# Output product through four half tiles of PSUM, reloads on SyncE's queue in a new order, four high parts on ScalarE, and an earlier request for the second quarter of the chunks

## The chip, the cores and the metric

The kernel runs on all eight cores of one Trainium2 chip, four on each die. Each core has its own copy of the program and its own slice of the output; there is no exchange between cores. The metric is the device time of the slowest core in microseconds, the median of several executions. Engines are named PE (TensorE), DVE (VectorE), ACT (ScalarE), POOL (GpSimd) and SP (SyncE, which here only issues transfers). PSUM is the memory in which TensorE accumulates: four tiles of 128x1024 fp32 values here, each of two half tiles of 512 columns.

## The reference, cut to what matters

Two transformer blocks run in turn on a sequence of 1024 positions and 1024 features. The first block has a token mixer (a gated short convolution beside an RWKV-7 recurrence with 8 heads of 64) and a channel mixer; the second has two attentions and a feed-forward stage. The change lies in the token mixer of the first block: in its recurrence, and in the product with `w_out` and the norm behind it.

```python
y = _wkv7(r4, d4, k4, v4, kk, a4)                   # recurrence over 1024 steps
y_b = _head_group_norm(y, lnx_w, lnx_b)             # mean and variance over each head
y_b = (y_b + bonus.reshape(b, t, RWKV_DIM)).astype(xn.dtype) * g
return jnp.einsum('bte,ed->btd', jnp.concatenate([y_a, y_b], axis=-1), w_out)
...
h = h + _rms_norm(mix, post_mix_g[l])
ffn = _channel_mixer(_rms_norm(h, pre_ffn_g[l]), ...)
```

## The kernel before, in words

**Layout.** Every core computes the first block for the whole prefix that it needs, padded to 1024 positions, and the second block for its own 128 positions. Activations lie with features on the 128 partitions and positions along the free dimension, in tiles `[P, n, T]`. A matrix product in fp32 is made of three passes: operands are split into a high part (rounded to fp32r) and a low part (the rest), and hi*hi, lo*hi and hi*lo are accumulated.

**Weights.** They come in units of 128x1024 values (0.5 MB), numbered through the whole first part of the kernel: `U_OUT1` is the first unit of the product with `w_out`, 16 units long; the feed-forward stage begins at `U_FFN1` = `U_OUT1` + 16. There are two slots. SP's loop (lines 555 to 567) waits until unit n-2 is split (`w_ready`) and loads unit n. The high part is made by POOL (L588) or, for the units listed in `ACT_HIGHS`, by ACT in `weight_high` (L2155); the low part is made by POOL always (L599). A unit's high part may be written once unit n-2 has been used (`w_used`). TensorE waits for `w_ready`. SP's queue and ACT's queue each issue their transfers in the order of the program; an engine that waits at a semaphore holds all that stands behind it.

**The recurrence.** It runs in 16 chunks of 64 positions, with two streams s of two head pairs each. In a chunk PE makes z (products with the state), DVE copies z, PE makes u from it, DVE copies u, and PE makes the new state and the output. Transposed operands and pair products of the next chunk stand beside them. kappa, beta and the pair matrix `w_all` were spilled to HBM before and come back in four quarters of four chunks each: `chunks_reload(g)` on SP. `keep_off(g)` (L1519, DVE) waits for quarter g and multiplies its part of `w_all` by a mask; `off_first`/`off_second` on PE use it two chunks ahead. In the DVE program `keep_off(g + 1)` stands at the head of chunks 1, 5 and 9, ahead of the copies of z (L1579). `first_reload` on SP asks for quarter 0, the first half of the convolution output, g2 (a weight for the gate products) once DVE has done its last mix, and then, after the u products of chunk 0, for quarter 1. Between the steps of a chunk PE fills in output products of the convolution half (L837, 24 matmuls in chunk 1, then 6 and 6) and gate products (L855). Their results are spilled to HBM: `o_scr` (L2217), `gate_scr` (L2259).

**The norm over heads.** Its first half (positions 0 to 511) is worked into chunks 9 to 14. The second half follows behind chunk 15: means on PE (L873), `centre` on DVE (L1529), `squares` on ACT (L2237), variances on PE (L877), `factors` on ACT (Ln L2244 and Exp L2247, with a table load ahead of each), four steps `head_norm` on DVE for each of four tiles (L1538, L1540, and L1544 twice, which need the reloaded `bon` and `gate`), `normed_hi` on ACT (L2251) and `normed_lo` on DVE (L1335).

**The output product.** The recurrence half of `w_out` is multiplied here (L980), 8 tiles of the output for each of two halves b of the positions, 12 matmuls of 128x512 a tile, one weight unit (`U_OUT1 + 8` onward) for two tiles. Tile m of half b goes to `ps[m % 2][:, HALVES[b]]`, so each half has two places, and tile m waits until DVE has added tile m-2 (`summed`, L1611) to `o1`, the reloaded convolution half. `OUT_SUMS` says how many sums DVE makes between its normalisations: none ahead of the first tile's, one behind it, two behind the others, the rest at the end. ACT issues in this order: bon and gate (`halves_in(1)`, L2233), the first half of `o1`, then, behind the squares, its second half (both L2309, 2 MB each), and behind the last `normed_hi` the eight tiles of x (`h`, L2316). Then `half_norms` follows: squares on ACT, their sums on PE (L967), the root, residuals (L1635, L1640) and low parts (L1336) on DVE, and the first products of the feed-forward stage (L1027).

The feed-forward stage (600 to 1340 us of the span) and the second block are not touched.

The names that the change and the prediction's steps touch: `ACT_HIGHS` (L135), `chunks_reload` (L521), `first_reload` (L531), the unit loop of SP (L555), `keep_off` (L1514), `summed` (L1607), `factors` (L2239), `normed_hi` (L2249), the reloads on ACT (L2302 to L2316).

Of the kernel before, what the change touches and what calls it, by code (L numbers as in the profile page):

```python
# [27 lines left out]
ALU = mybir.AluOpType  # L28
# [104 lines left out]

INVERSE_HIGHS = range(CONV1 + 6, UNITS_IN1)
ACT_HIGHS = (0, 1) + tuple(INVERSE_HIGHS) + tuple(range(U_FFN1 + 2, U_IN2))  # L135

# [41 lines left out]
def build_program(nc, x_in, p_in, weights, params, consts, dists, w2_in, a2_in, g2_in, eye_in, own_w, gain_in, out):  # L178
    ctx = ExitStack()
    with ctx:  # L180
# [318 lines left out]

        def in1_bank(n):  # L500

            return ps[0 if n == 2 else 2 + n % 2]
# [6 lines left out]
        def _(sp):  # L509
# [21 lines left out]
            def first_reload():  # L531
# [6 lines left out]
                conv_half(0)  # L538
                sp.wait_ge(*d_sh.at(14, "mix"))
                sp.dma_start(g2[:], g2_in).then_inc(g2_in_sem, 16)  # L540
                sp.wait_ge(*p_r.at(0, "u", 1))
                chunks_reload(1)
# [12 lines left out]
            for i in range(1, UNITS // 2):  # L555
                for s in range(2):
# [8 lines left out]
                    if 2 * i + s == U_OUT1 + 6:  # L565
                        chunks_reload(3)
                        sp.dma_start(dist[:], dists).then_inc(dist_in, 16)

# [46 lines left out]
        def _(pe):  # L615
# [353 lines left out]
            for b in range(2):  # L969

                for m in range(KT):
                    n = U_OUT1 + KT + b * KT // 2 + m // 2
                    pe.wait_ge(w_ready, n + 1)
                    if m > 1:
                        pe.wait_ge(*d_o1.at(KT * b + m - 2, "add"))
                    for k in range(NP):
                        if m == 0:
                            pe.wait_ge(*d_gl.at(NP * b + k, "lo"))
                        for j, (w, x) in enumerate(((w_hi, m1_hi), (w_hi, m1_lo), (w_lo, m1_hi))):
                            ins = mm(ps[m % 2][:, HALVES[b]], w[n % 2][:, NP * (m % 2) + k, :], x[:, k, HALVES[b]],  # L980
# [337 lines left out]
        def _(dve):  # L1318
# [253 lines left out]
            for c in range(NCH):  # L1572
                if c and c % (NCH // GR) == 1 and c < NCH - NCH // GR:
                    keep_off(c // (NCH // GR) + 1)

# [23 lines left out]
                if c + 1 < NCH:  # L1599
                    masked_pairs(c + 1, 1)  # L1600
                gn_slot(c, 4)
# [5 lines left out]
            def summed(b, m):  # L1607
# [3 lines left out]
                V.tensor_tensor(o1[:, m, HALVES[b]], o1[:, m, HALVES[b]], ps[m % 2][:, HALVES[b]], ALU.add).then_inc(*d_o1.inc("add"))  # L1611
# [385 lines left out]
        def _(act):  # L1997
# [152 lines left out]
            act.wait_ge(a_zero, 1)  # L2150
            def weight_high(n):
# [150 lines left out]
            for b in range(2):  # L2302
                act.wait_ge(o_out[b], 16 * KT)
            act.wait_ge(*d_gl.at(NP - 1, "lo"))
            for b in range(2):
                if b:
                    for i in range(NP):
                        squares(1, i)
                act.dma_start(o1[:, :, HALVES[b]], o_scr[:, :, HALVES[b]].rearrange("m p t -> p m t")).then_inc(o_in[b], 16)  # L2309
            factors(1, range(NP))  # L2310
            for i in range(NP):
                normed_hi(1, i)

            act.wait_ge(*d_gl.at(2 * NP - 1, "lo"))
            for m in range(KT):
                act.dma_start(h[:, m, :], x_in[m]).then_inc(x_ld[m], 16)  # L2316
# [395 lines left out]
```

## Time and profile before

| what | value |
|---|---|
| median of 3 runs | 1776.04 us (1775.81 to 1777.44) |
| the profiled execution's own time | 1791.91 us |
| its span on the slowest core (core 2) | 1789.8 us |
| spans of all cores | 1761.0 to 1789.8 us |
| PE busy | 1706.2 us, 95% of the span |
| DVE busy | 1039.0 us, 58% |
| ACT busy | 540.8 us, 30% |
| POOL busy | 425.6 us, 24% |

All rows below are of core 2, the slowest of the profiled execution, where nothing else is said. Times are in us from the start of its span, durations of single instructions in the page's groups in ns. A timeline row gives start, duration, engine, line, operation, output<-input and, in brackets, how long the engine had been idle and what released it. The chain of waits follows the instruction that ended last back to what released it; a share of the chain is time that nothing else could have hidden. PEld is the weight load of TensorE, PEclk the granted share of TensorE's full clock.

### The profile page before, as it was taken

What the parts mean: (1) busy time and instruction counts of PE and PEld (TensorE: products, weight loads), DVE (VectorE), ACT (ScalarE), POOL (GpSimd) and SP (SyncE); (2) the same over time, 40 slices, a digit from 0 to 9 for tenths busy, and PEclk for the clock granted to TensorE, in tenths of its full rate; (3) what the DMA queues carried; (4) which work ended last, traced back from release to release, by engine and by line L of the source; (5) the groups of instructions that cost most, each with busy time, mean ns of one, the idle gap of its engine ahead of it and who ended that gap; (6) DMA issues with size and microseconds to landing.
All of it is one profiled execution on the core that took longest, in us unless ns stands there. A gap on an engine that the chain in (4) does not pass through costs nothing.

```text
span 1789.8 us, 24663 instructions; the slowest of 8 cores (1761.0 to 1789.8 us)
## 1 busy us (share of the span) xinstructions
PE 1706.2 (95%) x10670; PEld 1318.4 (74%) x10670; DVE 1039.0 (58%) x1099; ACT 540.8 (30%) x705; POOL 425.6 (24%) x170
## 2 busy tenths in 40 slices
PE   7999999969897999999999999999999899999998
PEld 5777788857675658888888888888887477666675
DVE  5566789523355477575575575575575653233784
ACT  5443311223352352111111111111111650033674
POOL 2443332322323502222222222222221244100000
PEclk9999999989998888899999999999999999999999
DMA  6123343443416501111111111111111012493893
GB/s 190 37 89 100 94 154 106 130 126 124 124 62 188 153 12 48 48 47 48 47 48 48 47 48 49 54 48 51 47 48 36 24 37 81 123 341 115 294 332 126
DMA packets 77594, 175.61 MB, mean 98 GB/s; under 512 B 26408, under 2 KB 32936, under 8 KB 77488
## 3 DMA queue, kind: packets, MB, share of 16 engines
q1 hardware_dynamic: 43312, 137.44, 24.1%
q10 hardware_dynamic: 34176, 36.61, 6.7%
q8 instruction: 84, 1.38, 0.3%
q14 instruction: 22, 0.18, 0.0%
HBM read 154.07 MB, written 19.92 MB: 97 GB/s over the span
## 4 chain that ended last, share of the span: by engine, by line
PE 86%; DVE 5%; DMA 4%; ACT 2%; issue 1%; POOL 1%; SPq 0%; ACTq 0%; DVEq 0%; POOLq 0%
PE ps L626 41%; PE ps L1010 12%; PE ps L1080 4%; PE ps L1251 4%; PE ps L837 3%; PE ps L741 2%; PE ps L967 2%; PE ps L1027 2%; PE ps L1113 2%; PE ps L1127 2%; PE ps L980 2%; PE ps L648 1%; PE ps L683 1%; DMA o<-o_scr 1%; PE ps L1046 1%
## 5 line engine op out<-in xcount | busy, mean ns | idle before, releaser
L599 POOL TENSOR_TENSOR w_lo<-w_raw,w_hi 128x1024 fp32r<-128x1024 f32 x118 | 297.7, 2523 | 653.8 <-ACT w_hi L2155 650.2
L626 PE MATMUL ps<-u_hi,w_hi 128*128 128x512 f32 x1072 | 339.5, 398 | 12.2 <-DVE w_lo L1335 10.7
L626 PE MATMUL ps<-u_lo,w_hi 128*128 128x512 f32 x1072 | 333.9, 393 | 0.0
L626 PE MATMUL ps<-u_hi,w_lo 128*128 128x512 f32 x1072 | 333.5, 393 | 0.0
L626 PEld LDWEIGHTS ps<-u_hi,w_hi 128*128 128x128 f32 x1072 | 203.4, 190 | 60.4 <-DVE w_lo L1335 10.7
L626 PEld LDWEIGHTS ps<-u_lo,w_hi 128*128 128x128 f32 x1072 | 203.9, 190 | 42.7
L626 PEld LDWEIGHTS ps<-u_hi,w_lo 128*128 128x128 f32 x1072 | 203.9, 190 | 42.7
L588 POOL TENSOR_TENSOR w_hi<-w_raw,cst 128x1024 fp32r<-128x1024 f32 x46 | 118.9, 2585 | 426.2 <-PE ps L626 147.7
L2155 ACT ACTIVATE w_hi<-w_raw 128x1024 fp32r<-128x1024 f32 x72 | 76.2, 1058 | 341.3 <-PE ps L626 248.7
L1699 DVE TENSOR_TENSOR o<-o,ps 128x1024 f32<-128x1024 f32 x72 | 87.6, 1217 | 45.5 <-PE ps L1010 45.0
L1010 PE MATMUL ps<-f_hi,w_hi 128*128 128x512 f32 x320 | 100.8, 396 | 0.1
L1010 PE MATMUL ps<-f_lo,w_hi 128*128 128x512 f32 x320 | 99.9, 394 | 0.0
L1010 PE MATMUL ps<-f_hi,w_lo 128*128 128x512 f32 x320 | 99.8, 394 | 0.0
L1704 DVE TENSOR_TENSOR fpg<-ps,rs 128x1024 f32<-128x1024 f32 x22 | 27.0, 1226 | 103.0 <-PE ps L626 102.9
L1335 DVE TENSOR_TENSOR own_lo<-ring,own_hi 128x1024 fp32r<-128x1024 f32 x64 | 75.2, 1221 | 15.4 <-ACT own_hi L2474 13.6
L1708 DVE TENSOR_TENSOR fpu<-ps,rs 128x1024 f32<-128x1024 f32 x22 | 27.0, 1226 | 87.6 <-PE ps L626 87.6
L2375 ACT ACTIVATE f_hi<-sq 128x1024 fp32r<-128x1024 f32 x21 | 22.3, 1061 | 177.0 <-DVE sq L1750 177.0
L1010 PEld LDWEIGHTS ps<-f_hi,w_hi 128*128 128x128 f32 x320 | 60.4, 191 | 15.6 <-DVE o L1699 3.5
L1010 PEld LDWEIGHTS ps<-f_lo,w_hi 128*128 128x128 f32 x320 | 61.1, 191 | 12.8
L1010 PEld LDWEIGHTS ps<-f_hi,w_lo 128*128 128x128 f32 x320 | 61.0, 191 | 12.8
L2474 ACT ACTIVATE own_hi<-ring 128x1024 fp32r<-128x1024 f32 x64 | 65.8, 1056 | 14.3 <-PE ps L1251 14.3
L1679 DVE TENSOR_SCALAR sums<-fpg,par 128x1024 f32<-128x1024 f32 x22 | 63.3, 2879 | 0.8
(365 smaller groups left out, 2909.8 us busy)
## 6 DMA issues: line engine op xcount, KB each, us to landing
w_raw<-weights SPq DMA_DIRECT2D x120, 512.0 KB, 3.7
ring<-own_weights SPq DMA_DIRECT2D x114, 512.0 KB, 11.4
x<-xT SPq DMA_DIRECT2D x8, 512.0 KB, 12.3
o_scr<-o_st ACTq DMA_DIRECT2D x16, 256.0 KB, 2.8
o<-o_scr ACTq DMA_DIRECT2D x2, 2048.0 KB, 21.2
h<-xT ACTq DMA_DIRECT2D x8, 512.0 KB, 9.3
bon_scr<-q ACTq DMA_DIRECT2D x4, 512.0 KB, 2.7
kap_scr<-k_st ACTq DMA_DIRECT2D x4, 512.0 KB, 2.8
```

The lines of the kernel that those rows point to most:

```text
L588: return nc.gpsimd.tensor_tensor(dst, src, ones, ALU.mult)
L599: nc.gpsimd.tensor_tensor(w_lo[s][:], w_raw[s][:], w_hi[s][:].bitcast(F32), ALU.subtract).then_inc(w_ready, 1)
L626: ins = mm(acc[:, c], w[s][:, k, :], x[:, c], start=start and j == 0, stop=stop and j == 2)
L837: ins = mm(ps[1][:, HT:], w[n % 2][:, NP * (j % 2) + k, :], x[b][:, k, :], start=k + q == 0, stop=k == NP - 1 and q == 2)
L1010: ins = mm(ps[2 + m % 2][:, c], w[u % 2][:, 4 * t + g, :], x[:, b, c], start=t + q == 0, stop=t == 1 and q == 2)
L1080: ins = mm(ps[j % 2][:, c], w[n % 2][:, k, :], x[:, k, c], start=k == 0 and q == 0, stop=k == KT - 1 and q == 2)
L1251: ins = mm(acc[:, c], x[:, k, :], w[:, c], start=first and k + j == 0, stop=last and k == KT - 1 and j == 2)
L1335: return V.tensor_tensor(dst, src, hi.bitcast(F32), ALU.subtract)
L1679: V.tensor_scalar(dst[:], src[:, 2:], par[:, bass.ds(tile_ + fc + 4 * NF1, 1)], par[:, bass.ds(tile_ + PAR["ffn_conv_b"], 1)], ALU.mult, A ...
L1699: V.tensor_tensor(o1[:, m, :], o1[:, m, :], ps[2 + m % 2][:], ALU.add).then_inc(*d_fa.inc(f"add{m}"))
L2155: A(w_hi[n % 2][:], w_raw[n % 2][:], ACT.Copy).then_inc(*a_wh.inc("hi"))
L2474: A(own_hi[n % HB][:], ring[n % RING][:], ACT.Copy).then_inc(*a_wh.inc("hi"))
```

## The change

The second quarter: `chunks_reload(1)` on SP now waits for the z products of chunk 0 (stream 0) in place of the u products (stream 1), and stands ahead of the wait for DVE's last mix and of the load of g2. `keep_off(g + 1)` moves from the head of chunks 1, 5 and 9 to their end, behind the masked pairs of the next chunk.

The output product: tile m of a half goes to one of four half tiles, `ps[m % 2]` with the half chosen by `m % 4 // 2`, in both halves b; it waits for the sum four tiles before, counted through both halves. The two reloads of `o1` and the eight of x move from ACT to SP: `sums_reload(0)` behind the load of unit `U_OUT1 + 10`, `sums_reload(1)` behind `U_OUT1 + 12`, `x_reload` behind `U_OUT1 + 15`. ACT runs a tiny Ln (`next_table`, on one column) behind the squares. The high parts of units `U_OUT1 + 10` to `+ 13` are made by ACT: the first behind the factors, the second behind two `normed_hi`, the last two behind the other two `normed_hi`.

```diff
--- before.py
+++ after.py
@@ -131,8 +131,9 @@
 UNITS = U_IN2 + UNITS_IN2
 assert UNITS % 2 == 0
 
+OUT1_HIGHS = range(U_OUT1 + KT + 2, U_OUT1 + KT + 6)
 INVERSE_HIGHS = range(CONV1 + 6, UNITS_IN1)
-ACT_HIGHS = (0, 1) + tuple(INVERSE_HIGHS) + tuple(range(U_FFN1 + 2, U_IN2))
+ACT_HIGHS = (0, 1) + tuple(INVERSE_HIGHS) + tuple(OUT1_HIGHS) + tuple(range(U_FFN1 + 2, U_IN2))
 
 
 PAR = {}
@@ -497,6 +498,10 @@
 
         LAST_TILES = (ps[2], ps[3], ps[0], ps[1])
 
+        def out1_bank(m):
+
+            return ps[m % 2][:, HALVES[m % 4 // 2]]
+
         def in1_bank(n):
 
             return ps[0 if n == 2 else 2 + n % 2]
@@ -536,10 +541,22 @@
                 chunks_reload(0)
                 sp.wait_ge(w_used, UNITS_IN1)
                 conv_half(0)
+                sp.wait_ge(*p_r.at(0, "z", 0))
+                chunks_reload(1)
                 sp.wait_ge(*d_sh.at(14, "mix"))
                 sp.dma_start(g2[:], g2_in).then_inc(g2_in_sem, 16)
-                sp.wait_ge(*p_r.at(0, "u", 1))
-                chunks_reload(1)
+
+            def sums_reload(b):
+
+                for q in range(2):
+                    sp.wait_ge(o_out[q], 16 * KT)
+                sp.wait_ge(*d_gl.at(NP - 1, "lo"))
+                sp.dma_start(o1[:, :, HALVES[b]], o_scr[:, :, HALVES[b]].rearrange("m p t -> p m t")).then_inc(o_in[b], 16)
+
+            def x_reload():
+                sp.wait_ge(*d_gl.at(2 * NP - 1, "lo"))
+                for m in range(KT):
+                    sp.dma_start(h[:, m, :], x_in[m]).then_inc(x_ld[m], 16)
 
             sp.dma_start(par[:], params).then_inc(par_in, 16)
             for m in range(KT):
@@ -565,6 +582,10 @@
                     if 2 * i + s == U_OUT1 + 6:
                         chunks_reload(3)
                         sp.dma_start(dist[:], dists).then_inc(dist_in, 16)
+                    if 2 * i + s in (U_OUT1 + KT + 2, U_OUT1 + KT + 4):
+                        sums_reload((2 * i + s - U_OUT1 - KT - 2) // 2)
+                    if 2 * i + s == U_OUT1 + KT + 7:
+                        x_reload()
 
             for n in range(OWN_UNITS):
                 if n == 0:
@@ -971,13 +992,13 @@
                 for m in range(KT):
                     n = U_OUT1 + KT + b * KT // 2 + m // 2
                     pe.wait_ge(w_ready, n + 1)
-                    if m > 1:
-                        pe.wait_ge(*d_o1.at(KT * b + m - 2, "add"))
+                    if KT * b + m > 3:
+                        pe.wait_ge(*d_o1.at(KT * b + m - 4, "add"))
                     for k in range(NP):
                         if m == 0:
                             pe.wait_ge(*d_gl.at(NP * b + k, "lo"))
                         for j, (w, x) in enumerate(((w_hi, m1_hi), (w_hi, m1_lo), (w_lo, m1_hi))):
-                            ins = mm(ps[m % 2][:, HALVES[b]], w[n % 2][:, NP * (m % 2) + k, :], x[:, k, HALVES[b]],
+                            ins = mm(out1_bank(m), w[n % 2][:, NP * (m % 2) + k, :], x[:, k, HALVES[b]],
                                      start=k + j == 0, stop=k == NP - 1 and j == 2)
                     ins.then_inc(*((w_used, 1) if m % 2 else p_o1.inc("m")))
                     if b and m < NP:
@@ -1570,9 +1591,6 @@
                 masked_pairs(0, s)
             dve.wait_ge(*d_ri.at(0, "s"))
             for c in range(NCH):
-                if c and c % (NCH // GR) == 1 and c < NCH - NCH // GR:
-                    keep_off(c // (NCH // GR) + 1)
-
                 def copied(name, q, dst):
                     for s in range(2):
                         dve.wait_ge(*p_r.at(c, name, s))
@@ -1598,6 +1616,8 @@
                 gn_slot(c, 3)
                 if c + 1 < NCH:
                     masked_pairs(c + 1, 1)
+                if c and c % (NCH // GR) == 1 and c < NCH - NCH // GR:
+                    keep_off(c // (NCH // GR) + 1)
                 gn_slot(c, 4)
 
 
@@ -1608,7 +1628,7 @@
 
                 dve.wait_ge(o_in[b], 16)
                 dve.wait_ge(*((w_used, U_OUT1 + KT + b * KT // 2 + m // 2 + 1) if m % 2 else p_o1.at((KT * b + m) // 2, "m")))
-                V.tensor_tensor(o1[:, m, HALVES[b]], o1[:, m, HALVES[b]], ps[m % 2][:, HALVES[b]], ALU.add).then_inc(*d_o1.inc("add"))
+                V.tensor_tensor(o1[:, m, HALVES[b]], o1[:, m, HALVES[b]], out1_bank(m), ALU.add).then_inc(*d_o1.inc("add"))
 
             for m in range(OUT_SUMS[NP]):
                 summed(0, m)
@@ -2148,6 +2168,9 @@
               ACT.Copy, scale=0.0).then_inc(a_zero, 1)
             blocks_in(1)
             act.wait_ge(a_zero, 1)
+            def next_table():
+                A(derived[:, 31:32], pcol("rms_eps"), ACT.Ln)
+
             def weight_high(n):
 
                 act.wait_ge(w_landed[n % 2], 16 * (n // 2) + 16)
@@ -2299,21 +2322,19 @@
 
 
             halves_in(1)
-            for b in range(2):
-                act.wait_ge(o_out[b], 16 * KT)
-            act.wait_ge(*d_gl.at(NP - 1, "lo"))
-            for b in range(2):
-                if b:
-                    for i in range(NP):
-                        squares(1, i)
-                act.dma_start(o1[:, :, HALVES[b]], o_scr[:, :, HALVES[b]].rearrange("m p t -> p m t")).then_inc(o_in[b], 16)
+            for i in range(NP):
+                squares(1, i)
+            next_table()
             factors(1, range(NP))
-            for i in range(NP):
+            weight_high(OUT1_HIGHS[0])
+            normed_hi(1, 0)
+            normed_hi(1, 1)
+            weight_high(OUT1_HIGHS[1])
+            for i in (2, 3):
                 normed_hi(1, i)
-
-            act.wait_ge(*d_gl.at(2 * NP - 1, "lo"))
-            for m in range(KT):
-                act.dma_start(h[:, m, :], x_in[m]).then_inc(x_ld[m], 16)
+            for n in OUT1_HIGHS[2:]:
+                weight_high(n)
+
             def half_square(q, b, m):
                 i = KT * (2 * q + b) + m
                 if i > 3:
```

## Rows read from the trace of the kernel before

**Rows 1.** The page, part 4: share of the chain by engine
```profile
PE 86%; DVE 5%; DMA 4%; ACT 2%; issue 1%; POOL 1%; SPq 0%; ACTq 0%; DVEq 0%; POOLq 0%
```

**Rows 2.** Waits of 350 to 380 us: who waited for whom, us, times, longest
```profile
DVE w_all L1519 <- DMA w_all<-wall_scr: 11.3, 1, 11.3
PEld ps L760 <- DVE z_m L1579: 10.5, 1, 10.5
```

**Rows 3.** Timeline of PE in the output product; in brackets the idle time before
```profile
564.10 0.76 PE L980 MATMUL ps<-m_hi,w_hi 128*128 128x512 f32 x1 [8.10 <-DVE o L1611]
...
576.18 0.47 PE L980 MATMUL ps<-m_hi,w_hi 128*128 128x512 f32 x1 [1.54 <-DVE o L1611]
...
585.84 0.76 PE L980 MATMUL ps<-m_hi,w_hi 128*128 128x512 f32 x1 [3.95 <-DVE o L1611]
...
592.95 1.88 PE L967 MATMUL ps<-sq,cst 128*128 128x512 f32 x4
```

**Rows 4.** Chain of waits in order of time: start, us, what
```profile
363.88 9.92 DMA w_all<-wall_scr
378.13 3.32 PE ps L855 x4
...
409.16 1.72 PE ps L855 x4
...
545.45 17.79 DMA o<-o_scr
...
884.15 43.52 PE ps L626 x192
```

**Rows 5.** Timeline of SP's queue
```profile
360.61 0.35 SPq L540 DMA_DIRECT2D g<-g2p  x1
```

**Rows 6.** Timelines of DVE, ACT and POOL in chunks 0 and 1
```profile
354.42 0.29 DVE L1579 COPY z_m<-ps 128x128 f32<-128x128 f32 x1 [2.58 <-PE ps L741]
...
365.13 1.04 ACT L2179 ACTIVATE sg<-sg 128x1024 f32<-128x1024 f32 x1
...
365.30 4.50 POOL L609 TENSOR_TENSOR ya_lo<-ya_raw,ya_hi 128x2048 fp32r<-128x2048 f32 x1 [12.17 <-ACT ya_hi L2212]
```

**Rows 7.** Waits of 350 to 380 us on core 5
```profile
PEld ps L760 <- DVE z_m L1579: 7.6, 1, 7.6
```

**Rows 8.** Timeline of ACT around the output product
```profile
552.12 1.28 ACT L2244 ACT_TABLE_LOAD   x1 [3.78 <-issue]
...
586.92 4.69 ACTq L2316 DMA_DIRECT2D h<-xT  x8
```

**Rows 9.** Timeline of DVE around the output product
```profile
557.82 1.23 DVE L1538 TENSOR_TENSOR gn_t<-gn_t 128x512 f32<-128x512 f32 x1 [11.33 <-ACT gn_t L2247]
...
563.87 0.68 DVE L1538 TENSOR_TENSOR gn_t<-gn_t 128x512 f32<-128x512 f32 x1
...
566.51 0.68 DVE L1335 TENSOR_TENSOR m_lo<-gn_t,m_hi 128x512 fp32r<-128x512 f32 x1
...
572.55 2.89 DVE L1335 TENSOR_TENSOR m_lo<-gn_t,m_hi 128x512 fp32r<-128x512 f32 x1
```

**Rows 10.** Reload of gate (two transfers): time to landing
```profile
DMA to landing us min/median/max: 10.5/11.9/13.2
```

**Rows 11.** The page, part 5: high parts on POOL and on ACT
```profile
L588 POOL TENSOR_TENSOR w_hi<-w_raw,cst 128x1024 fp32r<-128x1024 f32 x46 | 118.9, 2585 | 426.2 <-PE ps L626 147.7
L2155 ACT ACTIVATE w_hi<-w_raw 128x1024 fp32r<-128x1024 f32 x72 | 76.2, 1058 | 341.3 <-PE ps L626 248.7
```

**Rows 12.** Stretch of 600 to 780 us on cores 2 and 5: busy by engine, clock, DMA
```profile
600.00:780.00 180.00, 178.12 (x632) 134.09 (x631) 112.26 (x102) 56.18 (x71) 43.50 (x18) 0.84 0.15 46
...
600.00:780.00 180.00, 173.64 (x708) 131.91 (x707) 123.48 (x111) 59.93 (x74) 44.67 (x19) 1.00 0.15 47
```

**Rows 13.** Cores: span, mean granted clock
```profile
core 2: 1789.8 us, clock 0.969
...
core 5: 1770.9 us, clock 0.985
```

## The prediction

> **What bounds the kernel now.** I read the chain of waits first. TensorE holds 86% of it [rows 1], so only time in which TensorE waits or runs at a low clock is to be had. The list of waits for the two stretches that the diff touches then shows two such places. The first is in chunk 1 of the recurrence: VectorE waits 11.3 us for the second quarter of w_all, because `keep_off(1)` stands ahead of the copies of z, and TensorE waits 10.5 us for that copy [rows 2]. The second is the output product L980: TensorE waits 8.10, 1.54 and 3.95 us for sums of VectorE, 13.6 us together [rows 3]. The reader should also see what follows such idle time. After the first, four gate products take 3.32 us that take 1.72 us two chunks later [rows 4]. In the second, at the full spacing of 0.227 us a matmul (192 in 43.52 us [rows 4]), the 36 from 564.10 to 574.64 should need 8.2 us and took 10.5, and the 24 from 585.84 to 592.95 should need 5.4 and took 7.1 [rows 3]: 4.0 us lost after the idle time beside the 13.6 us of it.
>
> **Part 1, the second quarter.** SP asks for it at 361 us, since it stands behind g2, whose issue at 360.61 waited for VectorE's mix [rows 5]; its last piece lands at 373.80 [rows 4]. The change hangs it on TensorE's first z products, which are over when VectorE copies z at 354.42 [rows 6], and puts g2 behind it. So the four transfers are issued 6.5 us sooner and without the 0.5 MB of g2 ahead: with the old 12.8 us they land at 367.2, without g2's share (0.5 of 2 MB) nearer 364. `keep_off(1)` now stands at the end of chunk 1. Counted with the old durations and without the wait, that is at 371, so the load has 4 us or more to spare, and the multiplication (1.2 us) lies beside TensorE's 24 fill products. TensorE's wait goes: 10.3 to 10.5 us. The clock it lost goes too: 1.6 us on the gate products and, by estimate from the u products beside them, 0.5 us. Sum 12.4 us. What is late next: the gate products want g2 and the second sigmoid at 367.4; g2 is issued at 360.6 as before and then behind w_all, so it is there at about 366 to 367, the sigmoid at 366.2 [rows 6]. The fill products want ya_lo at 370.6; POOL ends it at 369.8 [rows 6]. Both just fit, with about 0.5 and 0.8 us to spare. Other cores lose less in the same wait, core 5 only 7.6 us [rows 7], so the part is worth 7.6 to 12.4 us; I take 12.4, the core of the profile. The `keep_off` of quarters 3 and 4 also move by one chunk; their data is there long before, each is 1.2 us of VectorE beside fill products, and I price them at nothing (2.4 us if TensorE came to wait for both).
>
> **Part 2, the output product.** Step by step on the times of the trace, as if part 1 had not moved them.
> ScalarE. The issue of the second o1 reload held it for 3.78 us before the table load at 552.12 [rows 8]. That issue goes to SP, and the table of Ln is loaded right after the squares. The factors come 3.6 us sooner, and VectorE's first normalisation, which waited for them until 557.82 [rows 9], can start at 554.2.
> The loads. It then needs bon and gate. The last of gate lands 13.2 us after its issue, at 557.9 [rows 10], and the first half of o1, behind it on ScalarE's queue, 17.79 us after 545.45, at 563.24 [rows 4]. With o1 on SP the bytes are the same, only the weight unit U_OUT1+11 (0.5 of 4.5 MB, some 2 us) now comes behind it. So o1 lands near 561.7 if the engines move bytes all that time, as I take them to. VectorE's two last steps of the first normalisation (1.4 us) and gate at 557.9 stay ahead of that. First sum at 561.8, done 562.6: 1.4 us sooner. The page "DMA: Bandwidth & Descriptors" of the Trainium skill (section "Issuing engines are not separate DMA queues") says that transfers started by different engines run on the same 16 DMA engines and interleave, which only saves issue time. By it gate would be slowed to about 560.4 and the first sum would come at 561.9, 0.1 us off the other count.
> TensorE. Four half tiles let tiles 2 and 3 of the first half run at once: from 555.8 to 561.3. The 8.10 us of waiting becomes 1.5, and the fall of the clock behind it should go. Tile 4 runs 562.8 to 565.5.
> VectorE. Its order is unchanged: a normalisation (2.64 us, 563.87 to 566.51), a lo, then sums [rows 9]. Each VectorE operation that meets a running POOL operation is held until that ends: the lo at 572.55, with a w_hi on POOL, took 2.89 us, the one at 566.51, with none, 0.68 [rows 9]. Four w_hi of some 2.59 us leave POOL; on ScalarE one takes 1.06 us [rows 11]. Four w_lo stay. Second normalisation to 565.2, sum 1 done 566.5, sum 2 567.1; third (held 2.2 us by POOL's w_lo of U_OUT1+11, 567.1 to 569.6) to 572.0, sum 3 done 573.2; fourth to 576.5, its lo held by the w_lo of U_OUT1+12 until 581.2.
> TensorE again. Tile 5 waits for sum 1: 566.6 to 569.3. Tile 6 waits for its weights (w_lo ends 569.6): 569.8 to 572.5. Tile 7: 573.3 to 576.1. Tile 0 of the second half wants U_OUT1+12: ScalarE makes its w_hi only behind the last `normed_hi`, at 577.2, and POOL's w_lo ends at 580.8. So TensorE starts at 581.0, and after this gap of 4.9 us I count 1.8 us of low clock, as after the one of 3.95. The tile ends at 585.6, in place of 592.95 [rows 3]. Gain 7.4 us. Behind it nothing is new: sums, squares and POOL's splits follow TensorE as before. The eight reloads of x leave ScalarE (4.69 us [rows 8]) and are issued by SP at about 584, 3 us sooner than now and 18 us before the first residual wants them; the next load behind them on SP is wanted 10 us later. I price them at nothing, at 2 us if a weight unit comes late. Bounds of part 2: nothing, if the late weights and held operations refill all gaps, and 17.6 us if all idle time and low clock goes (13.6 + 4.0).
>
> **Sum.** 12.4 + 7.4 = 19.8 us. The profiled execution took 1791.9 us, so it would take 1772.1. The timed median is 1776.0; the difference is the low clock of cores 2 and 3 behind 600 us, which most runs do not show, so I take 19.8 from the median: 1756.2.
>
> **Rivals.**
> A. Only the chunk wait goes. The sums queue up behind VectorE's normalisations and POOL's splits, so that the second half starts as late as now. For it: sum 1 stands behind a whole normalisation whatever PSUM allows, and the w_hi of U_OUT1+12 and +13 queue behind `normed_hi` on ScalarE. Against: three of four splits get shorter. 1776.0 - 12.4 = 1763.6, or 1768.4 with the 7.6 us of core 5.
> B. All of the idle time in part 2 goes too: 1776.0 - 12.4 - 17.6 = 1746.0. Against it stand the 4.9 us computed above.
> C. Slower. Place: the feed-forward stage, 600 to 1340 us. Mechanism: with less idle time ahead, the granted clock falls in it and stays low. Cores 2 and 3 had this in the profile: core 2 shows 0.84 from 600 to 780 us where core 5 shows 1.00 [rows 12], and its span is 18.9 us longer [rows 13], 0.105 us for each of those 180 us. Held over 740 us it would cost 78 us: 1756.2 + 78 = 1834. It decides once the slowest core has 190 us more of it than now, since 190 times 0.105 is the gain. Against: core 5 stayed at 1.00 (2.4 GHz), and its span is within 6 us of the timed median. The Trainium skill, in "TensorE: Matmul & The Clock Gate" ("What's actually happening" and the caveats behind "Seeing it yourself"), says that the clock goes to 13/16 once three cores of a die run dense matmuls. By that rule the whole stage would already run at 13/16 on every core, and the trace of core 5 disagrees.
> D. The early request does not act, because something else holds the quarter or g2 arrives late (it shares the queue now): then TensorE waits at the gate products. Each us there is lost whole; at 5 us, the uncontended landing of g2 told twice, the total is 1761.
>
> **How the numbers follow.** Forecast (both parts, 1751 to 1761) 0.55; A with D 0.24; B 0.09; some low clock as in the profiled run but in the timed ones, eating most of the gain (1770 to 1779), 0.08; C 0.04. The range from 1746 to 1768 holds B's end, the forecast and A, and leaves out the last two and the tails. No change (within 0.2%, 3.6 us, about what a measurement here can tell) comes from the 0.08: 0.04. Slower by more: C and 0.01 of the rest, 0.04. Faster 0.92.
>
> **What would show it.** In the profile after: VectorE's wait for w_all gone and TensorE's wait for z_m gone, w_all asked for at about 354.5; the four gate products of chunk 1 at 1.7 us; no wait over 1 us for g2 or ya_lo there. L980 waiting for sums under 5 us in all, its first three waits now short, and one new wait of 4 to 5 us for POOL's w_lo at the head of the second half; POOL's w_hi groups down from 46 to 42 and ScalarE's up from 72 to 76; the second half's first tile ends near 573, 19 to 20 us sooner. The forecast is wrong if TensorE waits at chunk 1 for another transfer, if the first sum is not at least 13 us sooner, or if the granted clock behind 600 us is below 1.00 on the slowest core in most runs.

## The result and the profile after

The change makes the kernel 0.61% faster: ratio 0.9939 [0.9924, 0.9954] to the kernel before, 10.8 us of 1776 (8.2 to 13.5) where 19.8 were forecast. The undisturbed executions took 1765.92 to 1768.71 us; in the other three, one of them the profiled one, the four cores of die 1 ran at a granted clock of 0.84 to 0.87, so everything below reads cores 0 to 3 of that profile:

```profile
core 0: 1755.8 us, clock 0.986
core 1: 1762.4 us, clock 0.986
core 2: 1757.4 us, clock 0.986
core 3: 1760.6 us, clock 0.987
core 4: 1921.7 us, clock 0.860
```

**Chunks.** SP's queue on core 1, timeline (start, duration, engine, line, operation). The quarter is asked for at 355.1, g2 behind it at 361.3, as forecast:

```profile
355.11 0.36 SPq L531 DMA_DIRECT2D kap_r<-kap_scr  x1
355.52 0.51 SPq L531 DMA_DIRECT2D bet<-bet_scr  x1
356.06 1.24 SPq L533 DMA_DIRECT2D w_all<-wall_scr  x2
361.33 0.35 SPq L547 DMA_DIRECT2D g<-g2p  x1
```

VectorE's wait for w_all and TensorE's for z_m [rows 2] are gone. In their place TensorE stands still in chunk 0 with no releaser. Its timeline on core 1, rows with idle time before them:

```profile
360.08 0.27 PE L762 MATMUL ps<-turns 64*64 64x64 f32 x2 [0.57 <-ACT f_m L2218]
364.55 0.37 PE L762 MATMUL ps<-u_m,turns 64*64 64x64 f32 x2 [2.85 <-issue]
```

The same stretch in windows of 3 us (length, then busy time of PE, PEld, DVE, ACT, POOL, then the granted clock, DMA share, GB/s):

```profile
357.00:360.00 3.00, 2.52 (x78) 2.38 (x72) 1.23 (x4) 1.75 (x4) 0.00 (x0) 0.88 0.90 248
360.00:363.00 3.00, 1.61 (x65) 1.40 (x65) 1.50 (x3) 0.39 (x2) 0.00 (x0) 1.00 0.97 245
363.00:366.00 3.00, 1.45 (x37) 1.33 (x39) 0.51 (x3) 0.00 (x0) 0.00 (x0) 0.76 1.04 254
366.00:369.00 3.00, 1.79 (x61) 1.69 (x60) 0.79 (x3) 2.36 (x6) 0.00 (x0) 0.50 0.77 310
369.00:372.00 3.00, 3.00 (x83) 2.81 (x80) 0.72 (x3) 2.60 (x4) 2.14 (x1) 0.60 0.00 0
```

The reader should see three things together: the DMA engines are full from 357 to 366, TensorE has 1.4 to 1.6 us of work in 3, and behind that its clock is granted at 0.50 (1.2 GHz), from 364.6 to 371.4. Cores 0, 2 and 3 show the same, with 3.0, 4.5 and 3.9 us of such idle time. It is called "issue" in the rows: the profile shows nothing that the engine waited for.

A table of the steps between VectorE's copies of z (the start of each chunk), mean of the eight cores of one profile each (of cores 0 to 3 for the changed kernel), in us, serves for all runs below. The four runs whose chunk part is that of the kernel before (e2, e3, e4, e9) show how far one profile can be trusted: they give 33.0 to 34.2, 24.2 to 25.2, 18.9 to 19.0, 33.3 to 34.0 and 176.1 to 178.5.

| kernel | chunks 0, 1 | 2, 3 | 4, 5 | 6 to 8 | chunk 0 to 15 |
|---|---|---|---|---|---|
| before | 33.8 | 24.1 | 18.9 | 32.9 | 176.4 |
| changed | 29.0 | 24.5 | 19.1 | 34.6 | 173.7 |
| chunks only | 28.8 | 24.5 | 19.0 | 34.6 | 173.7 |
| probe | 33.7 | 24.9 | 18.8 | 36.3 | 180.7 |
| quarter behind first | 23.1 | 24.1 | 19.2 | 33.5 | 166.7 |
| in pieces | 23.7 | 20.7 | 21.4 | 33.4 | 166.0 |
| short trains | 24.7 | 20.8 | 20.1 | 31.4 | 163.7 |
| g2 first | 23.2 | 21.0 | 19.6 | 30.8 | 161.0 |
| request alone | 23.7 | 24.4 | 18.9 | 33.2 | 167.0 |

**Output product.** From its first matmul to the first residual of VectorE core 0 takes 60.4 us (541.00 to 601.44), 67.1 before (543.36 to 610.44): 6.7 us gained. What it waits for in core 0, timeline:

```profile
555.00 0.47 PE L1001 MATMUL ps<-m_hi,w_hi 128*128 128x512 f32 x1 [2.51 <-DVE o L1631]
572.98 0.61 PE L1001 MATMUL ps<-m_hi,w_hi 128*128 128x512 f32 x1 [4.75 <-POOL w_lo L620]
```

Three waits for sums, 13.6 us on the core of [rows 3], are one of 2.5 and one of 4.75 for POOL. The making of high parts on the same core (line, operation, count, busy us, mean ns), 72 on ScalarE and 46 on POOL before [rows 11]:

```profile
L2178 ACT ACTIVATE w_hi<-w_raw 128x1024 fp32r<-128x1024 f32 x76 | 80.3, 1058 | 328.9 <-PE ps L647 238.0
L609 POOL TENSOR_TENSOR w_hi<-w_raw,cst 128x1024 fp32r<-128x1024 f32 x42 | 108.8, 2590 | 389.0 <-PE ps L647 147.3
```

The feed-forward stage keeps its clock. Window of core 0 (columns as above), against the 0.84 and 1.00 of [rows 12]:

```profile
600.00:780.00 180.00, 173.63 (x714) 133.09 (x713) 132.36 (x116) 55.64 (x68) 40.87 (x17) 1.00 0.13 41
```

### The profile page after: what moved, and what is told of

It reads as the page before. It is cut to its first block, busy times and chain, and to the rows that moved or that the text cites. A ratio compares the mean times of both kernels' runs of the same rounds, so it can differ in the third digit from the quotient of the medians.

```text
span 1921.7 us, 24668 instructions; the slowest of 8 cores (1755.8 to 1921.7 us)
## 1 busy us (share of the span) xinstructions
PE 1860.0 (97%) x10670; PEld 1447.0 (75%) x10670; DVE 1036.7 (54%) x1099; ACT 544.9 (28%) x710; POOL 415.0 (22%) x166
## 4 chain that ended last, share of the span: by engine, by line
PE 90%; DVE 4%; ACT 2%; DMA 2%; issue 1%; POOL 1%; ACTq 0%; SPq 0%; DVEq 0%; POOLq 0%
PE ps L647 43%; PE ps L1031 13%; PE ps L1101 4%; PE ps L1272 3%; PE ps L858 3%; PE ps L1134 3%; PE ps L762 2%; PE ps L988 2%; PE ps L1048 2%; PE ps L1148 2%; PE ps L669 2%; PE ps L1001 2%; PE ps L704 1%; PE ps L795 1%; PE ps L1067 1%
## 5 line engine op out<-in xcount | busy, mean ns | idle before, releaser
L647 PE MATMUL ps<-u_hi,w_hi 128*128 128x512 f32 x1072 | 375.7, 435 | 12.1 <-DVE w_lo L1356 11.2
L647 PE MATMUL ps<-u_lo,w_hi 128*128 128x512 f32 x1072 | 368.6, 429 | 0.0
L647 PE MATMUL ps<-u_hi,w_lo 128*128 128x512 f32 x1072 | 368.5, 429 | 0.0
L647 PEld LDWEIGHTS ps<-u_hi,w_hi 128*128 128x128 f32 x1072 | 230.2, 215 | 66.4 <-DVE w_lo L1356 11.5
L647 PEld LDWEIGHTS ps<-u_lo,w_hi 128*128 128x128 f32 x1072 | 230.8, 215 | 47.1
L647 PEld LDWEIGHTS ps<-u_hi,w_lo 128*128 128x128 f32 x1072 | 230.6, 215 | 47.0
L609 POOL TENSOR_TENSOR w_hi<-w_raw,cst 128x1024 fp32r<-128x1024 f32 x42 | 103.3, 2459 | 453.9 <-PE ps L647 188.2
L1031 PE MATMUL ps<-f_hi,w_hi 128*128 128x512 f32 x320 | 109.0, 425 | 0.0
L1031 PE MATMUL ps<-f_lo,w_hi 128*128 128x512 f32 x320 | 108.8, 424 | 0.0
L1031 PE MATMUL ps<-f_hi,w_lo 128*128 128x512 f32 x320 | 108.7, 424 | 0.0
L1031 PEld LDWEIGHTS ps<-f_hi,w_hi 128*128 128x128 f32 x320 | 67.7, 212 | 14.6 <-DVE o L1719 0.9
## 6 DMA issues: line engine op xcount, KB each, us to landing
ring<-own_weights SPq DMA_DIRECT2D x114, 512.0 KB, 10.3
x<-xT SPq DMA_DIRECT2D x8, 512.0 KB, 12.9
```

The lines of the kernel that those rows point to most:

```text
L609: return nc.gpsimd.tensor_tensor(dst, src, ones, ALU.mult)
L647: ins = mm(acc[:, c], w[s][:, k, :], x[:, c], start=start and j == 0, stop=stop and j == 2)
L1031: ins = mm(ps[2 + m % 2][:, c], w[u % 2][:, 4 * t + g, :], x[:, b, c], start=t + q == 0, stop=t == 1 and q == 2)
```

## The experiments

Ratios are to the kernel before, on the chip of the run, with 95% intervals. Theory F: TensorE's instructions come through the 16 DMA engines and wait behind the data of the quarter. Rival S: such a stall is due at this place whatever passes. Rival L: the loss against the forecast is in the output part. Every kernel computes the whole reference; the "probe" also copies data that nothing reads.

**1. The two parts apart.** Chunks only (e1): the kernel before with

```diff
+                sp.wait_ge(*p_r.at(0, "z", 0))
+                chunks_reload(1)
                 sp.wait_ge(*d_sh.at(14, "mix"))
                 sp.dma_start(g2[:], g2_in).then_inc(g2_in_sem, 16)
-                sp.wait_ge(*p_r.at(0, "u", 1))
-                chunks_reload(1)
...
+                    keep_off(c // (NCH // GR) + 1)
```

and `keep_off` gone from the head of the chunk. Output only (e2) is the rest of the change.

> The kernel before with the chunk part alone: the second quarter asked for behind the z products of chunk 0, keep_off at the end of its chunk. Theory F (instruction fetch): TensorE's new idle time labelled issue (1.5 to 3.3 us in chunk 0, up to 2.6 us in chunk 1) comes with the quarter's transfers, so the part is worth 2 to 6 us, near 4, ratio 0.9966 to 0.9989. The prediction's working (all waiting and low clock goes): 7.6 to 12.4 us, ratio 0.993 to 0.9957. Rival L (the part gave its full gain and something in the output part took it back): the same 7.6 to 12.4 us here.

> The kernel before with the output part alone: four half tiles, reloads on SP, four high parts on ScalarE. Theory F: this part gives what the prediction counted, 6 to 8 us (7.4 predicted, 6.6 to 6.7 read between the start of the output product and the first residual on cores 0 and 1 of the changed kernel), ratio 0.9955 to 0.9966. Rival L: 0 to 3 us, ratio 0.998 to 1.000.

Measured: 0.9968 [0.9957, 0.998], 5.7 us, and 0.9952 [0.9937, 0.9968], 8.5 us. The loss against the forecast is in part 1 (12.4 forecast), not in part 2 (7.4 forecast). The two add up to 14.2 us where the whole change gave 10.8; with intervals of 2 to 3 us on each of the three, that does not speak for or against an interaction.

**2. Whose instructions are late.** Chunks only has the longest idle time, on core 4:

```profile
358.28 0.27 PE L741 MATMUL ps<-turns 64*64 64x64 f32 x2 [0.57 <-ACT f_m L2194]
365.16 0.37 PE L741 MATMUL ps<-u_m,turns 64*64 64x64 f32 x2 [5.27 <-issue]
```

The profile lists a DMA queue q8 of kind instruction, packets of 16 KB. The queues of that core from 354 to 362 (packets, MB, share of the 16 engines):

```profile
q1 hardware_dynamic: 1371, 1.36, 69.7%
```

and from 362 to 363:

```profile
q1 hardware_dynamic: 164, 0.21, 109.6%
q8 instruction: 1, 0.02, 8.2%
```

The kernel before, same core, 354 to 362:

```profile
q1 hardware_dynamic: 216, 0.59, 23.7%
q8 instruction: 2, 0.03, 1.8%
```

While 1.4 MB of data pass, no instruction packet does; before, two did. The packets of this core start at 353.5 and then at 362.1; the idle time began at 359.9 and ended 3.0 us behind the start of the late packet. Between the two packets TensorE ran 225 matmuls and 225 weight loads, and in the 3 us behind the late one nothing (columns as above):

```profile
353.50:362.10 8.60, 5.55 (x225) 5.22 (x225) 3.02 (x7) 3.18 (x9) 0.04 (x1) 0.93 0.67 163
362.10:365.10 3.00, 0.00 (x0) 0.00 (x0) 0.00 (x0) 0.00 (x0) 0.00 (x0) 0.50 1.05 195
```

The changed kernel's core 1 shows packets at 353.0 and 361.5, the idle time ending at 364.55; before they stood at 352.4, 355.9 and 360.7, without idle time.

Two counts say more than these examples. Over the whole kernel before, core 4:

```profile
PE 1683.1 (95%) x10670; PEld 1301.7 (74%) x10670; DVE 1037.5 (59%) x1099; ACT 540.7 (31%) x705; POOL 425.3 (24%) x170
q8 instruction: 84, 1.38, 0.3%
```

TensorE has 21340 instructions, 254 for each of the 84 packets; VectorE, ScalarE and GpSimd together have 1974, 24 for each. So the packets of q8 are, by their number, TensorE's. And in the nine kernels of the table (cores 0 to 3 of the changed one), from 350 to 530 us, TensorE has 167 idle times of 1 us or more without a releaser: every one ends 2.2 to 3.5 us behind the start of the last q8 packet. Of all moments from 354 to 460 us, taken on cores 0 to 3 of the changed kernel and of chunks only, 22% lie that far behind one.

**3. A transfer and nothing else (e6).** Before, with 1.5 MB copied from one place of HBM to another behind the z products of chunk 5, where the kernel before had no idle time of this kind from 425 to 438 us on any core:

```diff
+                        sp.wait_ge(*p_r.at(5, "z", 0))
+                        sp.dma_start(probe_scr, weights[0:3]).then_inc(probe_in, 16)
```

> The kernel before with one more transfer on SP's queue: 1.5 MB of weights copied from HBM to HBM, issued behind the z products of chunk 5, where TensorE shows no issue idle time over 0.5 us; nothing waits for it but the end of the kernel. Theory F: TensorE shows new issue idle time of 1 to 4 us within the 10 us behind that request, and the kernel is 1 to 5 us slower. Rival S, or a theory in which the idle time comes from writes into SBUF: no new idle time there, within 1 us.

Measured 1.0004 [0.998, 1.0028], so between 4 us faster and 5 us slower; the mean span of the cores is 1770.7 us against 1769.4. The time can't tell the theory's 1 to 5 us from nothing. The trace tells more. Core 2, timeline and windows of the probe:

```profile
439.93 0.37 PE L746 MATMUL ps<-s_m,kap_r 64*64 64x64 f32 x2 [4.53 <-issue]
```

```profile
434.00:437.00 3.00, 1.40 (x70) 1.26 (x61) 0.29 (x1) 0.86 (x2) 2.92 (x2) 1.00 0.18 58
437.00:440.00 3.00, 0.07 (x5) 0.07 (x7) 0.00 (x0) 0.00 (x0) 1.65 (x1) 0.83 0.79 308
440.00:443.00 3.00, 3.00 (x72) 3.00 (x73) 0.58 (x2) 0.83 (x3) 0.00 (x0) 0.50 0.08 13
```

and the kernel before on that core:

```profile
434.00:437.00 3.00, 3.00 (x113) 2.90 (x110) 0.99 (x4) 1.32 (x4) 2.92 (x2) 1.00 0.03 5
437.00:440.00 3.00, 3.00 (x94) 2.39 (x94) 0.64 (x2) 0.28 (x1) 0.90 (x1) 1.00 0.59 159
440.00:443.00 3.00, 3.00 (x83) 2.35 (x75) 1.16 (x4) 1.94 (x6) 0.00 (x0) 1.00 1.05 397
```

The instruction packets of core 2 start at 426.9 and 437.7 with the probe, at 425.6, 431.1 and 435.1 without it. The two steps of chunks 5 and 6 took 22.2 us in place of 18.9, and the idle time without a releaser from 425 to 460 is 4.4 us a core in place of 2.2 (means of the cores). A transfer that nobody waits for makes this idle time: the trace bears theory F out, and what falls is that such a stall was due there anyway. In the time of the whole kernel 3.2 us is near the bound of the measurement, and it did not show.

**4. The quarter somewhere else (e5).** The changed kernel with

```diff
                 chunks_reload(0)
+                chunks_reload(1)
                 sp.wait_ge(w_used, UNITS_IN1)
                 conv_half(0)
-                sp.wait_ge(*p_r.at(0, "z", 0))
-                chunks_reload(1)
```

> The changed kernel, but the second quarter is asked for directly behind the first, near 338 us, while TensorE still runs the long matmuls of the last two input units; the convolution half and g2 come behind it. Theory F: its transfers are over near 350 us, before the streams of small matmuls of chunks 0 and 1, so the issue idle time there goes, and with it the fall of the clock: 3 to 8 us faster than the changed kernel, 14 to 19 us faster than the kernel before, ratio 0.989 to 0.992. Rival S (the idle time at that place belongs to the program, a fetch that is due there anyhow and was hidden in the wait before): it stays at 1.5 to 3.3 us, and the kernel is within 1 us of the changed one.

Measured 0.9903 [0.9884, 0.9921], 17.2 us, 6.4 more than the change. Chunks 0 and 1 take 23.1 us, 10.7 less than before. On the mean of the cores that is nearly all there was: TensorE's wait for z_m was 7.4 to 10.8 us long before, 8.9 in the mean, and with the 2.1 us of clock of the forecast that makes 11.0. It comes once the quarter, asked for at 340, travels ahead of chunk 0 (354) and not inside it. Window of core 0, where the changed kernel had 1.61 of 3 us busy:

```profile
357.00:360.00 3.00, 2.53 (x112) 2.27 (x112) 2.46 (x7) 0.77 (x4) 0.00 (x0) 1.00 0.16 29
```

**5. How long the train is (e7, e8, e10).** On top of run 4, quarters 3 and 4 in three requests each, behind z of chunks 2, 3, 4 and of 4, 5, 6 (e7):

```diff
-                        chunks_reload(2)
+                        chunks_reload(2, (2, 3, 4))
...
+                        chunks_reload(3, (4, 5, 6))
                         conv_half(1)
```

> The changed kernel with the second quarter requested right behind the first (as in the run that took 17 us off the kernel before), and the third and the fourth quarter not in one piece but in three each: 0.5 MB of kap behind the z products of chunk 2, 0.5 MB of bet behind those of chunk 3, 0.5 MB of w_all behind those of chunk 4; and for the fourth quarter behind chunks 4, 5 and 6, ahead of the second half of ya. My theory (the instruction fetch of TensorE stands in the DMA engines behind a long train of data): a train of 0.5 MB ends within 2 us, and the fetch is late by less than it has to spare; the idle time without a releaser at 390 us and at 430 us (2.6 and 2.5 us a core in the run it builds on) falls under 1 us each, the granted clock does not fall there, and the kernel is 6 to 9 us faster than that run: ratio to before 0.985 to 0.987. Rival, the stalls are due at this place whatever the DMA engines do: the idle time stays, ratio 0.990. Rival, each piece delays a fetch by itself, so three small stalls take the place of one: ratio 0.988 to 0.992, idle time without a releaser spread over chunks 2 to 6.

The 6 to 9 us of my theory did not come. The second rival was nearer, 0.9899 [0.9883, 0.9915], but not by its mechanism. Where kap, bet and w_all were apart, chunks 2 and 3 fell from 24.1 to 20.7 us. Where a weight unit, w_all, kap and bet (2 MB) came within 10 us, chunk 5 rose to 11.7, and 2 MB with ya kept the last stall: the gain was given back later. (That the 2 MB are the reason is read from the order of the requests; the next run tests it.) So the pieces were laid out to keep any 4 us to 1 MB, and two weight units went ahead of g2 (e8):

```diff
+                        chunks_reload(2, (None, (3, "z"), (3, "s")))
+                        sp.wait_ge(*p_r.at(4, "z", 0))
+                        kap_reload(3)
...
+                        chunks_reload(3, (False, (5, "z"), (5, "s")))
                         conv_half(1)
+                        sp.wait_ge(*p_r.at(7, "z", 0))
```

> The last run (quarters in pieces) with the pieces laid out again so that no more than 1 MB is asked for within any 4 us of the chunks: in that run the idle time without a releaser at chunk 3 fell from 2.5 to 0.3 us, but a new one of 1.2 to 2.6 us stood at 410 us, where w_all, a weight unit, kap and bet (2 MB) were asked for between 397 and 406, and the one at 430 stayed, where w_all, ya and a weight unit (2 MB) came together. Here bet and w_all of quarter 3 go behind z and s of chunk 3, kap of quarter 4 behind z of chunk 4, its bet and w_all behind z and s of chunk 5, ya's second half where it was, the weight unit behind it only after z of chunk 7; and the two weight units that stood behind g2 go ahead of it. Theory (a fetch of instructions waits behind the train of data ahead of it): both stalls fall under 1 us a core, steps of 9.5 to 10 us a chunk from chunk 3 to chunk 7 and about 10 for chunk 7 to 8, so 4 to 6 us faster than the last run: ratio to before 0.9865 to 0.988. Rival (the stall comes somewhere in any case, once per quarter): ratio 0.990 as in the last two runs. Rival (a weight unit is late now): a wait of the gate jobs for POOL's low part, ratio 0.991 or above.

Measured 0.9881 [0.9856, 0.9905]. Idle time without a releaser from 425 to 460 fell from 2.3 to 0.3 us a core, chunks 2 to 8 from 75.5 to 72.2 us. The mean of the cores' spans is 21.6 us below before on its chip, 18.7 in run e7: some 3 us more, where 4 to 6 were expected. Chunks 0 and 1 took 1.0 us longer, by my reading for the two units. With g2 back ahead of them (e10):

> The run with short trains, with one thing undone: g2 stands again ahead of the two weight units on SyncE's queue. In that run the trains of the third and fourth quarter were short and the idle time without a releaser there was down from 2.3 to 0.3 us, but the first two chunks took 24.7 us in place of 23.7 and 23.1, with 2.1 us of such idle time, because the two weight units now ran between 347 and 356, behind the second quarter and ya, in one train of more than 3 MB. Theory: with them behind g2 again the first two chunks take 23.1 to 23.8 us and all else stays, 0.5 to 1.5 us faster than the run with short trains, mean of the cores' spans 1747 to 1748. Rival, the difference is scatter of the cores: no change, within 0.5 us.

Chunks 0 and 1 are back at 23.2 us and the 15 steps at 161.0, the fewest of all; 0.9888 [0.9871, 0.9906] on another, slower chip (before 1787.7 us there) can't be told from e8. Both are the fastest versions here, 20 to 21 us below before.

**6. One request alone (e11).** The kernel before with `chunks_reload(1)` behind `chunks_reload(0)` and nothing else.

> The kernel before with one thing changed: the second quarter is requested right behind the first, so that it lands before chunk 0 begins. The masking of each later quarter stays at the head of its chunk, the output part as before. Theory: the wait and the clock behind it go (chunks 0 and 1 took 34.8 us, 23.1 with the request there and the masking moved), the masking of 1.2 us at the head of chunks 1, 5 and 9 stands ahead of VectorE's copies and may cost TensorE up to 1.2 us each: 8 to 11.5 us faster than before, ratio 0.9935 to 0.9955. Rival, moving the masking is what pays: within 5 us of before, ratio over 0.997.

Measured 0.9953 [0.9938, 0.9968]: 8.4 us from one moved request, where part 1 gave 5.7; the intervals overlap, but the chunks take 167.0 us against 173.7. They took 166.7 in run 4, so moving `keep_off` is worth nothing that can be seen once the quarter is early.

**7. The pieces of part 2.** Half tiles alone (e3), reloads and table alone (e4), and part 2 without the half tiles (e9). The edit of e3, which e9 leaves out:

```diff
-                    if m > 1:
-                        pe.wait_ge(*d_o1.at(KT * b + m - 2, "add"))
+                    if KT * b + m > 3:
+                        pe.wait_ge(*d_o1.at(KT * b + m - 4, "add"))
...
-                            ins = mm(ps[m % 2][:, HALVES[b]], ...
+                            ins = mm(out1_bank(m), ...
```

> The kernel before with nothing but the four half tiles of PSUM. The whole output part gained 8.5 us in its own run. My theory: with four half tiles the first wait for a sum (8.1 us) shortens to about 2, since two more tiles fit ahead of the first sum, but the sums themselves still come when they did (o1 lands at the same time, POOL still makes the high parts), so what is gained at the head is partly waited for again behind it: 2 to 5 us faster than before, ratio 0.9972 to 0.9989. Rival, the banks are the whole of it: 8 us or more faster, ratio 0.9955 or below. Rival, sums alone set the end: within 1 us of before.

> The kernel before with the sums' and the x reloads issued by SyncE and the table of Ln asked for ahead of the factors; two tiles of PSUM used as before, no high part moved to ScalarE. The prediction priced this at: factors 3.6 us sooner, first sum 1.4 us sooner. TensorE's first wait hangs on that first sum, so 1 to 3 us faster than before (ratio 0.9983 to 0.9994). Rival, the order of the reloads is the whole of it: 7 us or more faster. Rival, worth nothing since POOL's splits set the second half: within 1 us of before. With the four half tiles alone at x and this at y, 8.5 - x - y is what the four high parts on ScalarE and the joining of the three give.

> The output part of the change without the four half tiles: reloads by SyncE and four high parts on ScalarE, two tiles of PSUM as before. The four half tiles alone cost 7 us; there POOL's splits for the tiles that TensorE ran early fell on VectorE's normalisation (its steps took 2.5 to 2.8 us in place of 0.6 to 0.7), so the first sum came 17.2 us behind the start of the product, in place of 12.9. My theory: each half of the change needs the other. Without the half tiles the first wait of 7 to 8 us stays and is followed by the low clock; the high parts still take POOL off VectorE's second to fourth normalisation, so the later two waits (1.5 and 3.9 us) shrink: 2 to 5 us faster than before, ratio 0.9972 to 0.9989, 3.5 to 6.5 us slower than the whole output part (0.9952). Rival, the high parts are the whole of it: ratio 0.9952 again. Rival, nothing without the half tiles: within 1 us of before.

The last column is the stretch from the product's first matmul to VectorE's first residual, mean of the eight cores of one profile, 67.7 us before:

| run | ratio | us | stretch |
|---|---|---|---|
| half tiles alone (e3) | 1.0045 [1.0027, 1.0063] | +8.0 | 71.5 |
| reloads and table alone (e4) | 0.9995 [0.9981, 1.0009] | -0.9 | 65.9 |
| part 2 without half tiles (e9) | 0.9957 [0.9941, 0.9973] | -7.6 | 58.7 |
| part 2 whole (e2) | 0.9952 [0.9937, 0.9968] | -8.5 | 61.0 |

My expectations of e3 and of e9 were both wrong, and e4 can't be told from no gain. VectorE and POOL of e3 on core 0, two timelines:

```profile
562.76 2.51 DVE L1544 TENSOR_SCALAR gn_t<-gn_t,par 128x512 f32<-128x512 f32 x1
565.31 2.79 DVE L1548 TENSOR_TENSOR gn_t<-gn_t,bon 128x512 f32<-128x512 f32 x1
568.13 2.71 DVE L1548 TENSOR_TENSOR gn_t<-gn_t,gate 128x512 f32<-128x512 f32 x1
```

```profile
562.25 2.73 POOL L603 TENSOR_TENSOR w_lo<-w_raw,w_hi 128x1024 fp32r<-128x1024 f32 x1
565.21 2.34 POOL L592 TENSOR_TENSOR w_hi<-w_raw,cst 128x1024 fp32r<-128x1024 f32 x1 [0.23 <-PE ps L984]
567.63 2.67 POOL L603 TENSOR_TENSOR w_lo<-w_raw,w_hi 128x1024 fp32r<-128x1024 f32 x1
```

With half tiles TensorE frees weight units early, POOL splits the next two at once, and each of VectorE's steps (0.55 to 0.69 us elsewhere) ends 0.3 to 0.6 us behind a POOL instruction. The first sum comes 17.2 us behind the product's start, in place of 12.9. This is the exclusive lock that the Trainium skill, "SBUF — State Buffer" ("SBUF: two separate sides"), describes for a VectorE operation with two inputs in SBUF, or in a two-port mode, beside GpSimd. The trace agrees, and shows the hold for TENSOR_SCALAR with its one tensor input too (2.51 us). In e9, on core 0, one wait is left:

```profile
564.68 0.77 PE L997 MATMUL ps<-m_hi,w_hi 128*128 128x512 f32 x1 [7.33 <-DVE o L1628]
```

7.3 us, against 2.5 and 4.75 in the changed kernel, 7.3 as well: the half tiles move part of the wait from the first half to the head of the second, where TensorE, now ahead, waits for POOL. The time can't tell e2 from e9, and the stretch is even 2.3 us shorter without the half tiles: its first sum comes 12.3 us behind the product's start, 13.1 with them. What pays is the four high parts on ScalarE, with the order of ScalarE around them: e9 less e4 is 6.7 us by time and 7.2 in the stretch.

## Why the prediction was wrong in part 1 and right in the size of part 2

- **The request and the landing: right.** Asked for at 355, no wait for w_all; g2, the sigmoid and ya_lo caused no wait of TensorE over 1 us.
- **"TensorE's wait goes ... The clock it lost goes too ... Sum 12.4 us": the step that failed.** The wait went, but I counted the transfer itself at nothing beside TensorE's work, with "4 us or more to spare" for the data and no term for the engine that computes meanwhile. Measured, chunks 0 and 1 gained 4.8 us, not 12.4: some 3 to 4.5 us of new idle time a core, in which instruction packets stood behind the quarter's data, and the low clock stayed. (1.4 us of the difference is that I took core 2 for all: its wait was 10.3 us, the cores' mean 8.9.) The gate products, forecast at 1.7 us, took 2.0 to 3.1. Chunks 6 to 8 took 1.7 us more, a good part of which may be the scatter between profiles. Part 1 gave 5.7 us timed. I had the hint: before, core 5 shows 2.11 us without a releaser at 365.86, ahead of its wait for z_m, core 3 has 1.56 and core 4 1.01, and these three have the shortest of the long waits (7.4, 7.9 and 8.3 us). There it cost nothing, as the wait behind it ended with the data. I took core 5's 7.6 us of [rows 7] for the low end of a range instead of asking what it was.
- **The price of wait and clock: right in size.** Run 4 gave 10.7 in the mean with the quarter elsewhere, inside my 7.6 to 12.4.
- **Part 2: right in size, partly by luck.** 7.4 forecast, 6.7 in the trace, 8.5 timed. The wait for POOL's w_lo was forecast at 4.9 us and is 4.75. The first sum was to come 1.4 us sooner; on core 0 it comes 13.2 us behind the product's start, 12.9 before, and in the mean it does not move (13.1). My sign of being wrong, a first sum less than 13 us sooner, came true: on core 2 it comes at 555.91, 7.3 us sooner. And the step that let the half tiles turn 8.10 us into 1.5 described a shift of the wait: without them the gain is the same within what the timing tells. The high parts on ScalarE, which I counted as shorter holds of VectorE, carry it.
- **Rivals.** A and B did not happen: part 2 paid, and its idle time is half there. C did not: clock 1.00 from 600 to 780. D in its form (g2 late) did not, but a loss at that place is what happened, through the instructions in place of g2: between the changed kernel and run 4, chunks 0 and 1 differ by 5.9 us.
- **The sum.** 19.8 less the 7.6 missing in chunks 0 and 1, the 1.7 of chunks 6 to 8 and the 0.7 missing in part 2 leaves 9.8; timed, 10.8. The total lies inside my range, near its upper end, by luck and not by mechanism: chunks 0 and 1 gave less than half of their 12.4.

## What to carry to other kernels

A load asked for sooner is not free because its data has slack: look at which engine streams many small instructions while it passes, and place it under few long ones, or cut it into short trains with gaps. Ask of idle time "issue" near a longer wait what it is: it may grow when the wait is removed, as here. And before giving TensorE more PSUM to run ahead, ask which engine its early release sets going, and whom that engine holds: here the same edit cost 8.0 us alone and was worth nothing that could be measured beside another.

## What the runs showed of the hardware

The profile counts packets of kind instruction among those of the core's 16 DMA engines. In the chunks before they start 3.4 to 5.5 us apart where no train of data passes; where 1.2 to 2.0 MB passed between two of them, they came 8.5 to 10.8 us apart, and TensorE stood still for 2.9 to 5.3 us (the three cases of sections 2 and 3). The 167 such idle times end 2.2 to 3.5 us behind the start of the last packet. The Trainium skill says in "SBUF — State Buffer" ("SBUF: two separate sides") that a DMA can't be slowed by a compute operation and vice versa. For the data paths nothing here speaks against it; for a whole kernel the trace disagrees, by way of the instructions. That these packets are TensorE's follows from their number (254 of its instructions for each); what holds them up inside the DMA engines is not shown, and a run with fewer instructions in the same chunk was not tried. After 2.85 us of such idle time in the changed kernel the clock was granted at 0.50 for 6.8 us (364.6 to 371.4); in the probe it fell inside the idle time of 4.53 us and stayed there as long (439.0 to 445.8). So a stall costs more than its own length.
